# Routing ahead of 33 expert blocks in another order: logits first, tables of two experts before the gather, bias split inside the first expert

## What was changed

The logits are accumulated over the eight h1 tiles as each becomes ready; the bias of h1 is added by ScalarE, no longer by VectorE. The token rows are turned after the logits, all copied out by ScalarE, through the four banks of the up projection. The 16 one-hot compares become one; masks and triangle are bfloat16 for the position matmuls, 8 in place of 14. Only the tables of experts 0 and 1 come before the gather; experts 0 to 11 and 16 to 18 make two more each. The raw biases are loaded at the start of the stage into a room of their own, copied to bfloat16 by ScalarE, and split further by VectorE in the midst of expert 0, where the bias is then added last. The first three weight pieces are split ahead of the gathered rows' own split.

```diff
...
-    mask = sb("mask", [128, NB, 32], stack=arena)
+    mask = sb("mask", [128, NB, 32], BF16, stack=arena)
+    trib = sb("trib", [128, 128], BF16, stack=arena)
+    onesb = sb("onesb", [128, 128], BF16, stack=arena)
...
+    arena_h = ExitStack()
+    bst = sb("bst", [128, 2 * D], stack=arena_h)
+    arena_h.close()
...
-        n = 8 * (e // 8) + 8 + 2 * (e % 8)
-        return [n, n + 1] if e % 8 < 4 and n < NE else []
+        if e < 12:
+            return [2 * e + 2, 2 * e + 3]
+        return [2 * e - 6, 2 * e - 5] if 16 <= e < 19 else []
...
-        e.wait_ge(*on("m.xl", 2 * n + 1))
-        if n == 0:
-            e.wait_ge(*on("m.bias"))
         bs = []
         for q in range(4):
             b, was = pu.take(("up", 4 * n + q), [("m.g" if q % 2 == 0 else "m.l", 2 * n + q // 2)])
             room(e, was)
-            mm(e, b[:, :], selb[:, n:n + 1].to_broadcast([96, 128]), bsp[:, up_cols(q)], True, False)
+            if n:
+                mm(e, b[:, :], selb[:, n:n + 1].to_broadcast([128, 128]), bsp[:, up_cols(q)], True, False)
             bs.append(b)
+        e.wait_ge(*on("m.xl", 2 * n + 1))
         for k in range(8):
             p = up_at(n) + k
...
-                            wlo[p % 4][:, c], False, k == 7)
+                            wlo[p % 4][:, c], n == 0 and k == 0, n > 0 and k == 7)
+            if n == 0 and k == 7:
+                e.wait_ge(*on("m.bias"))
+                for q in range(4):
+                    ins = mm(e, bs[q][:, :], selb[:, 0:1].to_broadcast([128, 128]), bsp[:, up_cols(q)], False, True)
             ins.then_inc(up("m.pc", p), 1)
...
-        for n in range(2 * NB):
-            blk, hf = divmod(n, 2)
-            b, was = pm.take(("m.row", n), [("m.rowA" if hf else "m.rowV", blk)])
-            room(e, was)
-            e.wait_ge(*on("m.h", 4 * hf + 3))
-            for k in range(4):
-                ins = e.transpose(b[:, blk_(k)], h1[:, 4 * hf + k, blk_(blk)], ident)
-            ins.then_inc(up("m.row", n), 1)
         b, was = pm.take(("m.lg",), [("m.lgb",)])
         room(e, was)
         rw = C("rw").rearrange("p (k n) -> p k n", k=8)
-        for blk in range(NB):
-            for k in range(8):
-                ins = mm(e, b[:, 32 * blk:32 * blk + 32], h1[:, k, blk_(blk)], rw[:, k, :], k == 0, k == 7)
+        for k in range(8):
+            e.wait_ge(*on("m.h", k))
+            for blk in range(NB):
+                ins = mm(e, b[:, 32 * blk:32 * blk + 32], h1[:, k, blk_(blk)], rw[:, k, :], k == 0 and blk == 0, k == 7)
         ins.then_inc(up("m.lg"), 1)
+        pe_rows_out(e, 0)
+        pe_rows_out(e, 1)
         b, was = pm.take(("m.pos",), [("m.cnt",)])
         room(e, was)
+        e.wait_ge(*on("m.trib"))
         e.wait_ge(*on("m.mask"))
-        for blk in range(NB):
-            for k in range(blk + 1):
-                mm(e, b[:, 32 * blk:32 * blk + 32], C("tri") if k == blk else ones[:, :], mask[:, k, :], k == 0, k == blk)
         for k in range(NB):
-            ins = mm(e, b[:, 128:160], ones[:, :], mask[:, k, :], k == 0, k == 3)
+            mm(e, b[:, 32 * k:32 * k + 32], trib[:, :], mask[:, k, :], k == 0, False)
+            ins = mm(e, b[:, 32 * k + 32:160], onesb[:, :], mask[:, k:k + 1, :].to_broadcast([128, NB - k, 32]), False, k == 3)
         ins.then_inc(up("m.pos"), 1)
+        pe_rows_out(e, 2)
+        pe_rows_out(e, 3)
...
-        pe_tables(e, range(8))
         pe_turn_x(e, 0)
...
+
+    def pe_rows_out(e, blk):
+
+        for hf in range(2):
+            b, was = pu.take(("m.row", 2 * blk + hf), [("m.row8", 2 * blk + hf)])
+            room(e, was)
+            for k in range(4):
+                ins = e.transpose(b[:, blk_(k)], h1[:, 4 * hf + k, blk_(blk)], ident)
+            ins.then_inc(up("m.row", 2 * blk + hf), 1)
...
-            e.wait_ge(*on("m.lg"))
+            e.wait_ge(*on("m.row", 7))
...
-        for blk in range(NB):
-            e.wait_ge(*on("m.row", 2 * blk + 1))
-            act(e, by8(hrow[blk], 1), of8(pm.at(("m.row", 2 * blk + 1))), ACT.Copy).then_inc(up("m.rowA", blk), 1)
+        for k in range(8):
+            e.wait_ge(*on("m.hm", k))
+            act(e, h1[:, k, :], h1[:, k, :], ACT.Identity, bias=modT[:, 24 + k:25 + k]).then_inc(up("m.h", k), 1)
+        e.wait_ge(*on("bup"))
+        act(e, bsp[:, :], bst[:, :], ACT.Copy).then_inc(up("m.bcast"), 1)
+        for n in range(2 * NB):
+            e.wait_ge(*on("m.row", n))
+            act(e, by8(hrow[n // 2], n % 2), of8(pu.at(("m.row", n))), ACT.Copy).then_inc(up("m.row8", n), 1)
         e.wait_ge(*on("m.gd"))
         act(e, gt[:, :, :], gt[:, :, :], ACT.Exp).then_inc(up("m.gexp"), 1)
+        for p in range(3):
+            act_piece(e, p)
         e.wait_ge(*on("m.gmt"))
         act(e, gmT[:, :], pm.at(("m.gm",))[0:32, :], ACT.Copy).then_inc(up("m.gmT"), 1)
         act_turn_x(e, 0)
-        for p in range(3):
-            act_piece(e, p)
...
-        for blk in range(NB):
-            e.wait_ge(*on("m.row", 2 * blk))
-            e.tensor_copy(by8(hrow[blk], 0), of8(pm.at(("m.row", 2 * blk)))).then_inc(up("m.rowV", blk), 1)
...
-        for blk in range(NB):
-            for j in range(4):
-                ts(e, oh[:, blk, j, :], io32, tif[:, blk, j:j + 1], ALU.is_equal).then_inc(v.up(), 1)
-        e.wait_ge(*v.last())
-        red(e, mask[:, :, :], oh[:, :, :, :].rearrange("p n j e -> p n e j"), ALU.add).then_inc(up("m.mask"), 1)
-        g1 = st[:, 0:4]
+        tt(e, oh[:, :, :, :].rearrange("p n j e -> p (n j) e"), bcm(io32, 4 * NB, 32),
+           bc(tif[:, :, :].rearrange("p n j -> p (n j)"), 4 * NB, 32), ALU.is_equal).then_inc(v.up(), 1)
+        e.wait_ge(*v.last())
+        red(e, posm[:, :, :], oh[:, :, :, :].rearrange("p n j e -> p n e j"), ALU.add).then_inc(v.up(), 1)
+        e.wait_ge(*v.last())
+        e.tensor_copy(mask[:, :, :], posm[:, :, :]).then_inc(up("m.mask"), 1)
...
-        e.wait_ge(*on("m.gexp"))
...
-        ts(e, posm[:, :, :], mask[:, :, :], -1.0, ALU.add, 1e6, ALU.mult).then_inc(v.up(), 1)
...
         tt(e, posm[:, :, :], posm[:, :, :], b[:, 0:128].rearrange("p (n e) -> p n e", n=NB), ALU.add).then_inc(v.up(), 1)
+        e.wait_ge(*v.last())
+        dve_hot(e, 0)
+        dve_hot(e, 1)
         e.tensor_copy(cnt[:, :], b[:, 128:160]).then_inc(up("m.cnt"), 1)
...
-        for blk in range(NB):
-            tk = C("tok", blk, blk + 1)
-            ts(e, vals[:, blk, :, 0], io32, 0.0, ALU.mult, tk, ALU.add).then_inc(v.up(), 1)
-            ts(e, vq[:, 256 + blk:257 + blk], tk, 4.0, ALU.mult, -4096.0, ALU.add).then_inc(v.up(), 1)
+        g1 = st[:, 0:4]
+        e.wait_ge(*on("m.gexp"))
...
+        dve_index(e, range(2))
...
-        for blk in range(NB):
-            ts(e, gm[:, blk, :], oh[:, blk, 0, :], gt[:, blk, 0:1], ALU.mult).then_inc(v.up(), 1)
-            for j in range(1, 4):
-                e.wait_ge(*v.last())
-                stt(e, gm[:, blk, :], oh[:, blk, j, :], gt[:, blk, j:j + 1], gm[:, blk, :], ALU.mult, ALU.add).then_inc(
-                    up("m.gm") if blk == 3 and j == 3 else v.up(), 1)
-        for n in range(8):
-            dve_hot(e, n)
-        dve_index(e, range(8))
...
-    def dve_bias(e):
-        e.wait_ge(*on("bup"))
-        for hf in range(2):
-            dst = bsp[:, 1024 * hf:1024 * hf + 1024]
-            e.tensor_copy(dst, xg[hf][0:96, :]).then_inc(v.up(), 1)
-            for j in (1, 2, 2):
-                pr = slice(32 * j, 32 * j + 32)
-                e.wait_ge(*v.last())
-                tt(e, xg[hf][pr, :], xg[hf][pr, :], dst[pr, :], ALU.subtract).then_inc(v.up(), 1)
-                e.wait_ge(*v.last())
-                e.tensor_copy(dst[pr, :], xg[hf][pr, :]).then_inc(v.up(), 1)
-        ts(e, selb[:, 0:32], io32[0:96, :], C("pmod")[0:96, :], ALU.is_equal).then_inc(up("m.bias"), 1)
+            e.tensor_copy(bsp[j:128, :], bst[j:128, :]).then_inc(v.up() if j == 64 else up("m.bias"), 1)
+            e.wait_ge(*(v.last() if j == 64 else on("m.bias")))
...
+        e.tensor_copy(trib[:, :], C("tri")).then_inc(v.up(), 1)
+        e.tensor_copy(onesb[:, :], ones[:, :]).then_inc(up("m.trib"), 1)
...
         for k in range(8):
-            stt(e, h1[:, k, :], xT[:, k, :], ab[:, 8 + k:9 + k], rstd[:, :], ALU.mult, ALU.mult).then_inc(v.up(), 1)
-            e.wait_ge(*v.last())
-            ts(e, h1[:, k, :], h1[:, k, :], modT[:, 24 + k:25 + k], ALU.add).then_inc(up("m.h", k), 1)
+            stt(e, h1[:, k, :], xT[:, k, :], ab[:, 8 + k:9 + k], rstd[:, :], ALU.mult, ALU.mult).then_inc(up("m.hm", k), 1)
         dve_router(e)
-        dve_bias(e)
-        dve_turn_x(e, 0)
         for p in range(3):
             dve_piece(e, p)
+        dve_turn_x(e, 0)
         for n in range(NX):
             for k in new_tables(n):
                 dve_hot(e, k)
             for pc in range(1 if n > 1 else 0, 8):
+                if n == 0 and pc == 3:
+                    dve_bias(e)
                 if pc == 5 and new_tables(n):
```

(135 more changed lines are left out.)

## The computation

```python
def moe(h, router_w, router_b, w_up, b_up, w_down, b_down):
    logits = xt @ router_w + router_b                      # [512, 32]
    top_vals, top_idx = lax.top_k(logits, TOP_K)           # 4 of 32
    gates = jax.nn.softmax(top_vals, axis=-1)
    ...                                                    # rows sorted by expert, in blocks of 128
    def expert_block(args):
        e, xb = args
        hu = xb @ w_up[e] + b_up[e]                        # [128, 2048]
        g = jnp.minimum(hu[:, :D_FF], SWIGLU_LIMIT)
        lin = jnp.clip(hu[:, D_FF:], -SWIGLU_LIMIT, SWIGLU_LIMIT)
        return ((lin + 1.0) * (g * jax.nn.sigmoid(SWIGLU_ALPHA * g))) @ w_down[e] + b_down[e]
    y_rows = lax.map(expert_block, (blk_expert, x_rows)).reshape(n_rows, d)
    ...                                                    # times the gates, added up per token
```

## The kernel as it stood

| | |
|---|---|
| median of 3 runs | 3267.61 us (3263.8 to 3267.83) |
| the profiled execution | 3274.01 us, its span 3272.2 us |
| mean granted TensorE clock | 0.903 of full |
| busy: PE, VectorE (DVE), ScalarE (ACT), GpSimd (POOL) | 2937.7, 2077.7, 1459.9, 794.1 us |
| DMA | 584.34 MB, 181 GB/s over the span (HBM) |

### Profiler output for the unedited kernel

One profiled execution on the slowest core, in us unless ns is written; L12 is line 12 of the kernel. 1 busy time (PEld: TensorE's weight loads), 2 busy tenths in 40 slices (PEclk: granted clock), 3 DMA queues, 4 the chain that ended last, 5 costly groups with the idle time before them and its releaser, 6 DMA issues.

```text
span 3272.2 us, 34608 instructions
## 1 busy us (share of the span) xinstructions
PE 2937.7 (90%) x13127; PEld 2208.2 (67%) x13127; DVE 2077.7 (63%) x2915; ACT 1459.9 (45%) x1837; POOL 794.1 (24%) x266
## 2 busy tenths in 40 slices
PE   3996898599999999999999977978999989799998
PEld 1445663578778777877777755756677767566776
DVE  4236642588999999999889854564444335644443
ACT  1124230166777766676777633333333223423331
POOL 0202500135454544445444420000000200000002
PEclk7996558599999999999999978988999998789999
DMA  6222201178998888888998972220111322110111
GB/s 236 72 81 93 74 30 53 64 301 356 360 363 351 346 336 315 352 342 357 362 360 341 356 279 77 66 78 26 52 52 41 114 91 66 64 52 32 46 52 52
DMA packets 105630, 584.34 MB, mean 179 GB/s; under 512 B 7824, under 2 KB 19088, under 8 KB 78448
## 3 DMA queue, kind: packets, MB, share of 16 engines
q1 hardware_dynamic: 91952, 531.91, 41.9%
q0 software_dynamic: 11888, 41.30, 3.4%
q10 hardware_dynamic: 1616, 8.82, 0.7%
HBM read 565.23 MB, written 25.69 MB: 181 GB/s over the span
## 4 chain that ended last, share of the span: by engine, by line
PE 54%; DVE 27%; DMA 7%; issue 7%; ACT 5%; POOL 0%; ACTq 0%; DVEq 0%; SPq 0%; POOLq 0%
PE ps L150 51%; DVE t_wl L154 12%; DMA t_w<-in_exp_w_down 6%; DVE t_ms L158 2%; ACT t_wh L170 2%; DVE t_xt L154 2%; PE ps L2097 2%; DVE t_a L162 1%; DVE t_ac L154 1%; DVE t_s L2696 1%; ACT t_s L170 1%; ACT L170 1%; ACT t_a L170 1%; DVE t_cst L154 1%; DVE t_ms L162 1%
## 5 line engine op out<-in xcount | busy, mean ns | idle before, releaser
L150 PE MATMUL ps<-t_wh,t_xt 128*128 128x512 f32 x3168 | 1026.2, 401 | 29.6 <-DVE t_wl L154 20.7
L170 ACT ACTIVATE t_wh<-t_w 128x2048 fp32r<-128x2048 f32 x396 | 749.1, 1919 | 324.4 <-PE ps L150 138.9
L154 DVE TENSOR_TENSOR t_wl<-t_w,t_wh 128x2048 fp32r<-128x2048 f32 x330 | 782.8, 2428 | 116.2 <-ACT t_wh L170 116.0
L150 PEld LDWEIGHTS ps<-t_wh,t_xt 128*128 128x128 f32 x3168 | 599.5, 189 | 190.0 <-DVE t_wl L154 37.2
L150 PE MATMUL ps<-t_wl,t_xt 128*128 128x512 f32 x1584 | 627.0, 396 | 0.0
L154 POOL TENSOR_TENSOR t_wl<-t_w,t_wh 128x2048 fp32r<-128x2048 f32 x66 | 347.6, 5266 | 385.4 <-ACT t_wh L170 385.4
L150 PE MATMUL ps<-t_hh,t_ph 128*128 128x512 f32 x800 | 330.3, 413 | 28.7 <-DVE t_hl L154 22.5
L154 POOL TENSOR_TENSOR t_pl<-t_w,t_ph 128x1024 fp32r<-128x1024 f32 (+1 forms) x32 | 76.0, 2374 | 1128.9 <-ACT t_ph L170 1128.9
L150 PEld LDWEIGHTS ps<-t_wl,t_xt 128*128 128x128 f32 x1584 | 299.9, 189 | 69.9
L150 PE MATMUL ps<-t_hl,t_ph 128*128 128x512 f32 x800 | 322.4, 403 | 0.0
L150 PE MATMUL ps<-t_hh,t_pl 128*128 128x512 f32 x800 | 321.8, 402 | 0.0
(11 more groups left out here) (367 smaller groups left out, 4106.8 us busy)
## 6 DMA issues: line engine op xcount, KB each, us to landing
t_w<-in_exp_w_up SPq DMA_DIRECT2D x132, 2048.0 KB, 8.4
t_w<-in_exp_w_down SPq DMA_DIRECT2D x66, 2048.0 KB, 9.3
t_w<-in_w_in SPq DMA_DIRECT2D x27, 2048.0 KB, 7.6
t_w<-in_ada_w SPq DMA_DIRECT2D x12, 2048.0 KB, 7.9
t_w<-in_w_out SPq DMA_DIRECT2D x6, 2048.0 KB, 7.5
t_yl<-yrd POOLq DMA_DIRECT2D x8, 1024.0 KB, 12.7
t_w<-in_cmp_w SPq DMA_DIRECT2D x4, 2048.0 KB, 7.9
xd<-t_xT ACTq DMA_DIRECT2D x2, 2048.0 KB, 6.6
```

Of the source, the lines that this page charges most:

```text
L150: return e.matmul(out, lhsT, rhs, start=start, stop=stop, skip_group_check=True)
L154: return e.tensor_tensor(out, a, b, op)
L170: return e.activation(out, a, f, bias=bias, scale=scale, accum_out=acc)
```

## A guess before measuring

The prediction took a serial VectorE-TensorE routing chain, then busy TensorE in the experts, as the bound: 50.5 us saved, less 5.5 for tables and 2 for the bias split, net 43, giving 3225 us, between 3213 and 3239.

## Measured

Run time went down by 1.2%.

| | before | after |
|---|---|---|
| median of four runs | 3266.46 us (3263.8 to 3267.83) | 3229.49 us (3226.87 to 3233.73) |
| ratio | | 0.9883 (0.9871 to 0.9895) |
| profiled span | 3272.2 us | 3231.9 us |
| mean granted TensorE clock | 0.903 | 0.910 |

The kernel is 37.0 us faster (34 to 42 by the interval). The kernel before was run a fourth time beside the changed one.

What follows compares the result with a forecast made beforehand.

Steps and rivals of the forecast that it cites:

- Nothing hid the chain: Routing stage, first h1 tile to expert 0's first up matmul: 85.0 us with nothing parallel, so removed chain time shortens the kernel.
- 50.5 us from the chain: Routing stage: shortened logits-to-gather chain puts expert 0's first up matmul near 597 us, some 50.5 us earlier.
- The logits were put at 9.89 us: Routing stage: logits take 9.89 us, can start behind the first h1 tile, and end near 574.
- the stated terms: Logits' end to indices (about 587): top-k and masks about 4.5 us, positions about 1.3, compare and two tables 3.4.
- The rows were forecast to be in DRAM with the indices: Ahead of the gather: the last rows are in DRAM at about 587 us, when the indices come; gather takes 4.57 us.
- 2 us given back by the bias split: Expert 0: rest of the bias split, about 7.6 us of VectorE, should hold TensorE up for about 2 us.
- 5.5 us given back by three more pairs of tables: Inside experts: three more pairs of tables cost 1.84 us of TensorE each, 5.5 us given back.
- The other side: Experts: less TensorE rest lowers the granted clock; 5% over some 1,270 us costs 64 us, 3289 us; chance of slower 0.03.

## Looking back

### Why the prediction was right, and which terms were off

The kernel got 37.0 us faster, 3266.46 to 3229.49 us, because the serial chain between the first block's activations and the first expert matmul went from 85.0 to 37.6 us. About 13 of these 47 us were given back in expert 0 (7.3) and experts 1 to 7 (5.9). That leaves 34 us; the last 3 can't be put down to the change.

The forecast was 50.5 us saved in the chain, 5.5 given back by tables that move into the experts and 2 by a bias split that moves into expert 0, net 43 and 3225 us. Point by point:

- **Nothing hid the chain.** That held: when TensorE turned the hidden rows of expert 0, the changed kernel was 39.9 us ahead, what the chain saved less what expert 0 lost.
- **50.5 us from the chain; measured 47.4.** The logits were put at 9.89 us, as before. They took 13.9, because TensorE had rested for 4.3 us just ahead of them and all 64 trace records of 32 columns, two for each float32 product, ran at the granted clock of 0.50 (1.2 GHz). Before, transposes of 128 columns ran ahead of them and the clock was 1.00 (2.4 GHz) when they began. With TensorE's rest filled by throwaway products they took 11.6 us; with all transposes put ahead of them again 8.4. From the logits' end to the indices about 13 us were forecast, though the stated terms make up only some 10; it took 10.2. The rows were forecast to be in DRAM with the indices, and the gather waited 2.2 us more for them; it then took 6.1 us, not 4.6. From the gather's end to the first matmul 3.7 us were needed where some 5.4 were left. Later by 4.3 us at the logits' end, sooner by 2.8, later by 2.2 and 1.5, sooner by 1.7: the misses go both ways and all but 3 us of them cancel.
- **2 us given back by the bias split; measured 7.3.** This is the term that was mis-sized most, and the 2 was a guess without a working. The work was counted rightly (about 7 us of VectorE) and taken as nearly hidden. It fell beside a subtraction of GpSimd and ended only after that one: the second bias subtraction took 6.59 us, and 2.29 with GpSimd's work moved away, which shortened expert 0 from 41.3 to 37.5 us. The other 3.5 us of the 7.3 stayed. The Trainium skill, SBUF — State Buffer, section "Who interferes with whom", says that a VectorE instruction with two SBUF inputs contends with a GpSimd instruction that reads SBUF, and that issue order decides which of the two is blocked. The trace agrees: GpSimd began first (615.28 us against 615.54) and ended at 619.98, VectorE 2.15 us later, about the 2.29 us that it takes alone.
- **5.5 us given back by three more pairs of tables; 5.9 lost over experts 1 to 7** (264.1 us before, 270.0 after). The closeness is partly luck, for this is not the same sum. Four of these experts, 4 to 7, make a pair that they didn't make, and took 152.7 us after 148.1: 1.2 us a pair and not 1.84, since TensorE had idle time there to take some of it in (5.4 us for the four, when the eight tables were put ahead of the gather again). Expert 19 makes none any more and took 37.0 us after 38.1. About 1.2 us more were lost in experts 1 to 3, whose number of tables didn't change; what lost them wasn't tested.
- **The other side, a lower clock in the experts for want of rest, didn't come:** the granted clock stayed at 1.00 in experts 4 to 7, and its mean over the kernel rose from 0.903 to 0.910.

The sum 47.4 - 7.3 - 5.9 is 34.2 us, and the lead at expert 7 was 34.0. By the terms the forecast of 43 was 9 us too high; the medians miss it by 6 only, because 3 us came from elsewhere. The profiled pair shows such a gain: expert 14, whose program the change doesn't touch, took 43.0 us before and 38.9 after. With TensorE's rest filled, a kernel that is the same there, at the same time within 0.1 us, took 43.0; in all seven traces it was 39 four times and 43 three times. So those 4 us switch from run to run and are no effect that can be put down to the change; what turns the switch wasn't tested. In the pair it is the order in which VectorE and GpSimd get to their subtractions that differs there. Whether this switch also makes the 3 us between the medians isn't known, since the other executions left no trace.

What brought the time is another matter than what the change names first. Undone one at a time, the reorderings were worth little: eight tables ahead of the gather lengthened the chain by 6.8 us and gave back about as much in the experts; the bias split ahead of the gather lengthened it by 7.3 us and shortened expert 0 by 6.3; rows turned ahead of the logits cost 2.1 us, no more than the chain differs between two traces of the same program there (37.6 and 36.0 us). If they add up, these take some 16 of the 47.4 us out of the chain, and 13.2 come back. The other 31 are work shortened or taken off the chain, as the two traces show it: the bias split from 13.9 us to 7.1, the position matmuls from 6.2 us to 0.5 at the same granted clock of 0.50 (bfloat16, 8 in place of 14), the 16 one-hot compares from 2.4 us to one of 0.7, the masks of the gates (4.0 us) moved behind the indices, the bias of h1 on ScalarE beside VectorE, and other small VectorE operations placed in waits or ahead of the chain. These were not undone one by one, so their shares are read from the traces and not shown by experiment.

### What to carry to other kernels

When an engine-hopping chain stands alone ahead of a stage that keeps TensorE busy, count as gain what is shortened or done in a wait; what was only moved into the busy stage came back there almost in full in this case (6.8 us of tables, 6.3 of 7.3 us of bias split). How much comes back depends on what runs beside it: with GpSimd's subtraction moved away, 3.5 us remained of the 7.3 that expert 0 had lost. Before moving two-operand VectorE work, look at what GpSimd does at that time. And take a TensorE duration over to a new place only together with the granted clock it was measured at.

### What the runs showed of the hardware

- In these traces being busy was not enough for TensorE to get or keep the higher clock. From 564.39 us the changed kernel's 64 logit records (128x128 stationary, 32 columns, float32) kept it fully busy for 13.9 us at the granted clock of 0.50; where they began at 1.00 the clock fell to 0.50 in the midst of them, in the kernel before, with the rest filled and with the rows turned first. In that last one they stood behind transposes of 128 columns, which began at 0.50 after a rest; the clock was 1.00 when the logits began.
- The granted clock of the same short stretch can differ from run to run: 16 row transposes of the same program took 3.40 us at 0.50 in one trace and 1.95 at 1.00 in another.
- The logit records cost 0.217 us each at 0.50 and 0.13 on average where most ran at 1.00 (8.43 us for 64).
- GpSimd's subtractions grow longer beside VectorE's as well: in expert 14 of the changed kernel one weight subtraction of GpSimd took 6.34 us, the same 4.75 with the rest filled, where VectorE's five in a row took 15.50 us, 4 more than five times 2.3.

The timelines of that place, changed kernel first (GpSimd, VectorE), then the kernel with the rest filled:

```profile
1155.69 6.34 POOL L154 TENSOR_TENSOR t_wl<-t_w,t_wh 128x2048 fp32r<-128x2048 f32 x1 [7.13 <-ACT t_wh L170]
...
1150.85 6.69 DVE L154 TENSOR_TENSOR t_wl<-t_w,t_wh 128x2048 fp32r<-128x2048 f32 x3
```

```profile
1155.10 4.75 POOL L154 TENSOR_TENSOR t_wl<-t_w,t_wh 128x2048 fp32r<-128x2048 f32 x1 [6.49 <-ACT t_wh L170]
...
1150.89 15.50 DVE L154 TENSOR_TENSOR t_wl<-t_w,t_wh 128x2048 fp32r<-128x2048 f32 x5
```
